# A decoder trunk on eight cores: the softmax rows scaled by ScalarE instead of VectorE

### What is the reference?

```python
def sliding_window_attention(q, k, v, sinks):          # 16 heads, 2 KV heads, window 128
    ...
    scores = jnp.where(mask, scores, -jnp.inf)
    m = jnp.maximum(jnp.max(scores, axis=-1, keepdims=True), sink)
    p = jnp.exp(scores - m)
    denom = jnp.sum(p, axis=-1, keepdims=True) + jnp.exp(sink - m)
    out = jnp.einsum('bnhgqk,bnkhd->bnqhgd', (p / denom).astype(v.dtype), v_band)

def reference(x, c, positions, ...):
    for l in range(DEPTH):
        h = rms_norm(x, norm1_w[l]) * (1 + sc1) + sh1
        q, k, v, z, gates = jnp.split(h @ w_in[l], ...)
        ...
        merged = gate_a * (y_sgu @ proj_a[l]) + gate_b * (y_attn @ proj_b[l])
        x = x + g1 * (merged @ w_out[l])
        h2 = rms_norm(x, norm2_w[l]) * (1 + sc2) + sh2
        x = x + g2 * conv_ffn(h2, ...)
    return rms_norm(x, final_norm_w)
```

### What was edited?

ScalarE gets a function `divide`, which takes the two scalings of a unit as activations (Copy with a scale per row). In a step it stands between the exponentials of unit w and the PT copy of unit w-2. VectorE keeps the reciprocal, at its old place at the end of the step, and signals it on a new semaphore, `rd_ready`. The transposes wait on `pn_ready` as before, which ScalarE now raises.

```diff
+        rd_ready = sem("rd_ready")
...
+            def divide(l, w):
+                t, qb, q, rows = unit(l, w)
+                n, kw = UNIT0[l] + w, sum(rows)
+                act.wait_ge(rd_ready, n + 1)
+                for h in range(KV_HEADS):
+                    c = SM[0:q, n % 2, h, 0:kw]
+                    ins = A(c, c, ACT.Copy, scale=RDEN[0:q, n % 2, h:h + 1])
+                ins.then_inc(pn_ready, 1)
...
                 for w in u.steps if u is not None else []:
                     if w < UNITS[u.l]:
                         exponentials(u.l, w)
+                    if 0 <= w - 1 < UNITS[u.l]:
+                        divide(u.l, w - 1)
                     if 0 <= w - 2 < UNITS[u.l]:
                         prob_copy(u.l, w - 2)
...
                 dve.wait_ge(p_ready, n + 1)
-                link(v.reciprocal(RDEN[0:q, n % 2, :], DEN[0:q, n % 2, :]))
-                for h in range(KV_HEADS):
-                    c = SM[0:q, n % 2, h, 0:kw]
-                    ins = v.tensor_scalar(c, c, RDEN[0:q, n % 2, h:h + 1], None, ALU.mult)
-                ins.then_inc(pn_ready, 1)
+                v.reciprocal(RDEN[0:q, n % 2, :], DEN[0:q, n % 2, :]).then_inc(rd_ready, 1)
```

### Where does the old version spend its time?

How to read it: one execution, slowest core, us unless ns; L and a number is a source line. 1 busy time by engine, 2 the same in 40 slices (tenths; PEclk the granted TensorE clock), 3 DMA queues, 4 the chain that set the end, 5 groups by cost and what they waited for, 6 DMA issues and landing times.

```text
span 663.8 us, 13165 instructions; the slowest of 8 cores (657.8 to 663.8 us)
## 1 busy us (share of the span) xinstructions
PE 593.6 (89%) x5526; PEld 546.7 (82%) x5526; DVE 399.2 (60%) x887; ACT 217.9 (33%) x463; POOL 17.8 (3%) x30
## 2 busy tenths in 40 slices
PE   0409999999999999889999979987999999989996
PEld 0208999988899999879999979886998889877773
DVE  1678955877777755788988879874255411231212
ACT  1428112223423100367676555413022320122212
POOL 0000002012000000000000010000000100000000
PEclk9958999999999999989999999997999999979999
DMA  8999999986699999937778799999999999999970
GB/s 200 323 335 331 322 302 340 312 311 238 239 314 334 346 332 319 332 120 255 240 260 270 218 339 341 331 335 342 345 342 330 318 347 324 343 313 335 336 272 17
DMA packets 36251, 197.56 MB, mean 298 GB/s; under 512 B 5088, under 2 KB 5728, under 8 KB 19296
## 3 DMA queue, kind: packets, MB, share of 16 engines
q1 hardware_dynamic: 35760, 196.16, 88.2%
q10 hardware_dynamic: 432, 0.55, 0.6%
HBM read 196.43 MB, written 0.26 MB: 296 GB/s over the span
## 4 chain that ended last, share of the span: by engine, by line
PE 77%; DMA 10%; DVE 5%; SPq 4%; issue 2%; ACT 1%; DVEq 0%; ACTq 0%
PE PS L721 40%; PE PS L701 12%; DMA WS<-weights 7%; PE PS L702 5%; SPq L562 3%; PE PS L739 3%; PE PS L755 3%; DMA ADA<-ada 3%; PE PS L647 3%; PE PS L844 2%; PE PS L845 2%; PE PS L846 2%; PE PS L674 2%; PE PS L857 2%; DVE WL L1115 1%
## 5 line engine op out<-in xcount | busy, mean ns | idle before, releaser
L721 PEld LDWEIGHTS PS<-HF,WS 128*64 128x64 f32 (+1 forms) x2164 | 183.6, 163 | 21.2 <-issue 17.6
L721 PE MATMUL PS<-HF,WS 128*64 128x66 f32 (+3 forms) x2164 | 192.9, 267 | 5.0 <-ACT HF L954 3.1
L1127 DVE CUSTOM_DVE_ANT_0 ADA<-ADA,COND 128x1024 f32<-128x1024 f32 x80 | 96.2, 1225 | 23.4 <-DMA ADA<-ada 23.1
L701 PE MATMUL PS<-H,WH 128*128 128x392 f32 x352 | 104.0, 366 | 4.3 <-DVE H L1186 4.3
L702 PE MATMUL PS<-H,WL 128*128 128x196 f32 x352 | 89.5, 254 | 0.0
L1115 DVE TENSOR_TENSOR WL<-WS,WH 128x2048 fp32r<-128x2048 f32 (+1 forms) x39 | 87.0, 2234 | 1.5 <-ACT WH L905 1.4
L905 ACT ACTIVATE WH<-WS 128x2048 fp32r<-128x2048 f32 (+1 forms) x39 | 72.3, 1867 | 37.0 <-DMA WS<-weights 37.0
L701 PEld LDWEIGHTS PS<-H,WH 128*128 128x128 f32 x352 | 67.0, 190 | 4.7 <-issue 4.5
L702 PEld LDWEIGHTS PS<-H,WL 128*128 128x128 f32 x352 | 68.1, 193 | 0.0
L701 PE MATMUL PS<-FF,WH 128*128 128x388 f32 x176 | 51.7, 364 | 7.5 <-DVE WL L1115 4.6
L1367 DVE SCALAR_TENSOR_TENSOR CV<-PS,COL,CV 128x194 f32<-128x194 f32 (+1 forms) x88 | 24.9, 345 | 51.0 <-ACT CV L997 51.0
(11 more groups left out here) (156 smaller groups left out, 719.5 us busy)
## 6 DMA issues: line engine op xcount, KB each, us to landing
WS<-weights SPq DMA_DIRECT2D x129, 1024.0 KB, 11.9
ADA<-ada SPq DMA_DIRECT2D x96, 512.0 KB, 12.8
WS<-weights SPq DMA_DIRECT2D x4, 768.0 KB, 14.3
LN<-ln SPq DMA_DIRECT2D x2, 1024.0 KB, 16.9
X<-x SPq DMA_DIRECT2D x1, 1296.0 KB, 17.3
MIXW<-mixw SPq DMA_DIRECT2D x2, 512.0 KB, 14.8
MIXB<-mixb SPq DMA_DIRECT2D x1, 784.0 KB, 11.4
CST<-consts SPq DMA_DIRECT2D x1, 768.0 KB, 29.3
```

What stands on the lines that cost most here:

```text
L701: mm(dst, WH[:, w, k, wc], x2, start=done + k == 0, stop=False)
L721: ins = mm(PS[p0:p0 + width, 2 * u.slot + j, 0:n], WS[w_slot[b]][:, k, c:c + width], src[:, done + k, c0:c0 + n], start=done + k == 0, sto ...
L1127: v.tensor_tensor_reduce(tile, tile, COND[:], 1.0, 0.0, ALU.mult, ALU.add, accum_out=ADA_SUM[:, n:n + 1]).then_inc(ada_sum, 1)
```

### How fast was the old version?

| | before |
|---|---|
| time, median of 2 runs | 667.75 us (667.08 to 668.42) |
| the profiled execution's own time | 665.71 us |
| its span, slowest core | 663.8 us (cores 657.8 to 663.8) |
| PE busy | 593.6 us (89%) |
| DVE busy | 399.2 us (60%) |
| ACT busy | 217.9 us (33%) |
| mean DMA rate | 298 GB/s |
| chain that ended last | PE 77%, DMA 10%, DVE 5%, SPq 4% |

### What was expected?

TensorE, busy 45.00 of 45 us in layer 0's attention, was taken as the bound. New waits of 2 to 4 us and under 1 us, mostly absorbed, made 667.75 + about 1 us: 668.7 us, range 666.0 to 672.5.

### Did it help?

The kernel now needs 0.68% more time.

The changed kernel took 672.46 us (median), against 667.5 us for the kernel before, run beside it. The ratio is 1.0068, with a 95% interval of 1.0056 to 1.0080: slower by about 4.5 us.

What follows compares the result with a forecast made beforehand.

Steps and rivals of the forecast that it cites:

- the step read as just in time: Layer 0 step: exponentials until 176.47, then 0.85 + 0.43 us, so ScalarE done at 177.8 against transposes at 177.85.
- The VectorE time taken away is worth nothing: Layer 0 attention: VectorE waits 17.4 us for TensorE's transposes, so the some 15 us removed over 24 units gain nothing.
- The price of a scaling on ScalarE: ScalarE gets 48 activations over the 24 units; a pair of scaled copies was estimated at 0.8 to 0.9 us.
- New TensorE waits of 2 to 4 us in layer 0 and under 1 us in layer 1: Attention steps: transposes need reciprocal, scaling and PT copy; 2 to 4 us over layer 0's 16 steps, under 1 in layer 1.
- 0.3 us was forecast: Layer 0 step with transposes at 173.98: 0.15 + 0.85 + 0.63 us and hand-overs from 172.47 end about 174.3.
- Most of it should be absorbed: Behind layer 0's attention, TensorE is held 11.82 us by weights not landed, absorbing most of the new waits; a little comes through.
- Faster by earlier ADA transfers: VectorE's earlier dot products free buffers, start transfers sooner and shorten the 11.82 us wait: 665 us; faster by over 2%: 0.01.
- Slower by 0.8 us in every step: Every step of both layers loses 0.8 us, 24 times, nothing absorbed: 687 us; slower by over 2%: 0.04.

### Why was the prediction right, and which of its steps failed?

The forecast was 668.7 us in a range of 666.0 to 672.5, and no change beyond 2%. The ratio of 1.0068 puts the kernel at about 672 us: inside the range, at its upper edge. The way in which TensorE loses time held. Two steps did not: that most of the loss would be absorbed, and that the step read as just in time stands for all its repeats; and the clock was missing. The forecast was a loss of 1 us where 4.5 were measured, and all of these errors go the same way, so that the time still lies in the range is in part luck.

**The main cause.** In every attention step ScalarE runs the exponentials, then the new scaling, then the PT copy (its copy of the transposed softmax rows out of PSUM), and TensorE's next transposes need the last two. In the steps where the exponentials end just ahead of the transposes, the 0.8 to 0.9 us of the scaling pushes the transposes back. From the first to the last scores matmul of a layer, which is its stretch here, layer 0 takes 86.51 us instead of 84.56 on all 8 cores, and layer 1 32.29 us instead of 31.60 on seven of them: together 2.64 us. With the scaling put ahead of the exponentials, same engines and same work, the time was 667.13 us, a ratio of 1.0006 to before. With VectorE scaling as before and idle activations of 0.89 us in that place of ScalarE's queue, the kernel was 0.54% slower, of the changed kernel's 0.68%.

**The VectorE time taken away is worth nothing.** The prediction said so because VectorE waited there for TensorE; this held. VectorE fell from 399.2 to 384.5 us busy, and its waits for TensorE's transposes in layer 0's attention grew from 17.4 to 27.2 us. The Trainium skill, page "Perfetto Trace Analysis", section "Optimization Strategies", says to improve those engines that block the critical path while the matmul engine waits. The trace agrees from the other side: TensorE waited for VectorE nowhere in that stretch, and 14.7 us less of VectorE's work bought nothing.

**The price of a scaling on ScalarE.** Estimated at 0.8 to 0.9 us a pair; it is 0.79 to 0.91 us. This held.

**New TensorE waits of 2 to 4 us in layer 0 and under 1 us in layer 1.** They are 1.95 and 0.69 us, so layer 0's is just below its range. Step by step it was half right. Layer 0 has four MIX users (weight blocks of the schedule that mix tokens), each with a GA user, a gate's block, behind it. For the transposes behind the fourth pair's MIX matmuls 0.3 us was forecast, and they came 0.17 us late; with the PT copy put ahead of the scaling they were on time, so there it was, as forecast, the copy behind a scaling that waits for the reciprocal. For those of its GA user nearly nothing was forecast, from a sum without the hand-overs between the engines, and in that user it held: they start 1.99 us after its first matmuls, as before. But the fourth pair is the only one of its kind. In the first three the transposes of the GA user came 0.55, 0.36 and 0.36 us late. In the kernel before, the exponentials start 0.28 us behind the GA user's first matmuls in these three, and 0.30 us ahead of them in the fourth, whose timeline was the one that the prediction read. VectorE's last operation ahead of them, the negated maximum, takes 0.41 to 0.42 us in the three and 0.17 in the fourth, and only in the three does GpSimd work beside it on mixing weights, for 2.3 us; whether the one causes the other, no run here tests. From the first to the fourth MIX matmuls 1.7 us are lost, and with the 0.17 us behind the fourth that is 1.9 of the 1.95 us.

**"Most of it should be absorbed": this step failed.** It rested on a piece of the chain that ended last, 11.82 us of weights' DMA from 257.52 us on, and read it as TensorE held for weights. The timeline of the kernel before shows what the engines did then, and below it a row of its DMA queue's waits between 240 and 290 us what the transfers of weights waited for (us in total, times, longest):

```profile
257.32 21.39 PE L721 MATMUL PS<-M,WS 128*128 128x196 f32 x128
257.52 0.33 SPq L592 DMA_DIRECT2D WS<-weights  x1
...
269.36 1.91 ACT L905 ACTIVATE WH<-WS 128x2048 fp32r<-128x2048 f32 x1 [5.03 <-DMA WS<-weights]
```

```profile
SPq L592 <- PE PS L721: 35.1, 8, 5.0
```

TensorE ran 128 matmuls without a break for 21.39 us. The one that waited for weights was ScalarE, converting a block for the next stage. And the transfer itself begins only at 257.52 us, where the piece of TensorE's matmuls ahead of it in the chain ends: the transfers waited 35.1 us, 8 times, for matmuls to free their blocks. By this order of events a TensorE that comes later frees the block later, and the 11.82 us move along instead of giving way. The runs fit that: with layer 0 alone changed, the median core was 1.96 us late at the end of its attention and still 1.78 us late at the end of the kernel.

**What the prediction did not have: the clock.** The waits explain 2.64 us of about 4.5. In layer 1 TensorE's one wait grew from 0.6 to 1.31 us, and on some cores the granted clock fell to its lower level 1.7 to 2.4 us behind the end of it. Such a core needs 33.8 to 35.8 us for the stretch instead of 32.3. It struck 10 of 32 cores in the four kernels with that wait, and none of 24 in the three without. The metric is the slowest of 8 cores, so a struck core among those that end late sets it. With layer 1 alone changed the kernel lost 2.7 us, 0.69 us of it in the stretch of every core; its four later cores lost 2.6 us on average and its four earlier ones 1.1. With three spare matmuls in the gap, no core of eight was struck and the ratio was 1.0040 instead of 1.0068. That the fall follows the wait is shown by the traces; what it costs the metric is known only roughly, as the two intervals touch at 1.0056. The Trainium skill, page "TensorE: Matmul & The Clock Gate", section "What's actually happening", says that the array's default state is throttled and activity releases it, between the two levels of 1.2 and 2.4 GHz. The traces agree: with the same wait filled with useless matmuls the clock stayed up on all eight cores, and the clock records show only full and half. Why some cores are struck by the same gap and others not, these runs don't show.

**The rivals.** Faster by earlier ADA transfers: the dot products waited for their tiles 33.0 us instead of 23.4, which fits a VectorE that got there earlier and stood idle; no gain came of it. Slower by 0.8 us in every step: it is about 0.6 us in three pairs of steps of layer 0 and 0.7 us in one step of layer 1, since elsewhere ScalarE had the time.

### What carries over to other kernels?

Moving work to an engine that is one third busy is free only where its queue has a gap at that place. Add up, for each hand-over back to the bottleneck, what now stands in that in-order queue since the last release, with the hand-overs, and put the moved work into the engine's own wait; here the same scaling one place earlier cost nothing (a ratio of 1.0006). Work that sum out for every repeat of a step: the one that was read here had 0.3 us to spare, and three like it had none. Before counting on a wait in the chain to absorb a delay, look in the timeline whether the bottleneck engine itself is idle then, and what starts the transfer at the head of it.

### What did the hardware show that was not expected?

A wait of 1.2 to 1.3 us of TensorE, in a stretch where it is otherwise busy, was followed on 10 of 32 cores by a granted clock at 1.2 GHz, and cost such a core 1.5 to 3.5 us in the stretch. A wait of 0.6 us at the same place, and shorter ones in layer 0, were followed by none. With matmuls in that gap whose results nobody uses, none of eight cores was struck, and the kernel took 669.46 us against 672.46 us, or 1.0040 against 1.0068 of the kernel before.
